# Local attention and mLSTM outputs interleaved with the stick-breaking units of a hybrid attention block

## What was changed

The stick and local stages become one stage. The units are ordered by pair of heads first, and each step of the local work stands behind a fixed unit, given by tables. The scores of a unit have one PSUM tile in place of two, since the local work needs three banks. GpSimd makes the differences of value rows in `project_view`, and they are stored in DRAM and loaded as such. The mLSTM decay weights are made in `window_and_states`. The products with `w_out` are a stage of their own, with a PSUM bank for each of 8 results, and the first two of eight pieces of `w_out` loaded ahead of it. The products with unread results are gone. The core of the diff:

```diff
+                def load_shift(h):
+                    sp.wait_ge(tok_out[h % 2], 32 * (h // 2 + 1))
+                    if h == 0:
+                        sp.wait_ge(stored["vs_zero"], 16)
+                    if h >= 2:
+                        sp.wait_ge(stored["steps"][h % 2], 16 * (h // 2))
+                    sp.dma_start(shift[h % 2][:], A["vs"][h * GROUP:(h + 1) * GROUP, :].rearrange("(t p) w -> p t w", p=P)).then_inc(shift_in[h % 2], 16)
+                def store_steps(h):
+                    sp.wait_ge(steps_made, h + 1)
+                    sp.dma_start(A["steps"][h * GROUP:(h + 1) * GROUP, :].rearrange("(t p) w -> p t w", p=P), shift[h % 2][:]).then_inc(stored["steps"][h % 2], 16)
...
+                    if 0 < g <= STEP_GROUPS:
+                        load_shift(g - 1)
+                    if 1 < g <= STEP_GROUPS + 1:
+                        store_steps(g - 2)
...
+                    if 0 < g <= STEP_GROUPS:
+                        h = g - 1
+                        pool.wait_ge(shift_in[h % 2], 16 * (h // 2 + 1))
+                        nc.gpsimd.tensor_tensor(shift[h % 2][:], shift[h % 2][:], tok[h % 2][:, :, VS_AT:], ALU.subtract).then_inc(steps_made, 1)
...
-KEY_TILES, KEY_RING = 4, 3
+KEY_TILES, KEY_RING = 4, 6
...
+    def load_block(self, queue, i):
+        a, n, b = i // KEY_BLOCKS, i % KEY_BLOCKS, i % KEY_RING
+        first = (KEY_BLOCKS - 1 - n) * KEY_BLOCK
         for part in range(2):
-            src = self.A["ks"][part].rearrange("(a p) t -> p a t", p=P)[:, :, block * KEY_BLOCK:(block + 1) * KEY_BLOCK]
-            queue.dma_start(self.keys[b][part].bitcast(F32), src).then_inc(self.kv_in[b], 16)
-        first = block * KEY_BLOCK
-        for dst, row in ((self.values[b], first + 1), (self.before[n % 2], first)):
-            queue.dma_start(dst[:], self.A["vs"][row:row + KEY_BLOCK, :].rearrange("(t p) w -> p t w", p=P)).then_inc(self.kv_in[b], 16)
+            queue.dma_start(self.keys[b][part].bitcast(F32), self.A["ks"][part][a * P:(a + 1) * P, first:first + KEY_BLOCK]).then_inc(self.kv_in[b], 16)
+        values = self.rows("vs", first + 1, a) if n == 0 else self.rows("steps", first, a)
+        queue.dma_start(self.values[b][:], values).then_inc(self.kv_in[b], 16)
...
+    def load_rows(self, queue):
+        for j in range(OWN):
+            tile = j * SEG + SEG - 1
+            rows = self.A["rows"][:, tile * P:(tile + 1) * P]
+            for dst, heads, count in ((self.arg[j], slice(0, ML_HEADS), P), (self.wq[j][:], slice(ML_HEADS, 2 * ML_HEADS), ML_DIM)):
+                queue.dma_start(dst, rows[heads, :].unsqueeze(0).to_broadcast([count, ML_HEADS, P])).then_inc(self.rows_in, 16)
...
+    def hide(self, pool, later):
+        pool.wait_ge(self.rows_in, 2 * OWN * 16)
+        pool.wait_ge(self.later_in, 16)
+        for arg in self.arg:
+            self.nc.gpsimd.tensor_tensor(arg, arg, later[:].unsqueeze(1).to_broadcast([P, ML_HEADS, P]), ALU.add).then_inc(self.hidden_later, 1)
+    def decay(self, act, cols):
+        for j, arg in enumerate(self.arg):
+            act.wait_ge(self.hidden_later, j + 1)
+            for h in range(ML_HEADS):
+                tile = j * SEG + SEG - 1
+                ins = self.nc.scalar.activation(arg[:, h, :], arg[:, h, :], ACT.Exp, scale=-1.0, bias=cols[:, tile, h:h + 1])
+            ins.then_inc(self.decayed, 1)
...
+    units = [(a, n, j) for a in range(PAIRS) for n in range(KEY_BLOCKS) for j in range(OWN - 1, (KEY_BLOCKS - 1 - n) // 2 - 1, -1)]
...
+    SCORES = {1: 0, 3: 1, 18: 2, 20: 3}
+    FRONT = {3: 0, 5: 1, 20: 2, 22: 3}
+    WEIGH = {6: (0, 1), 22: (2, 3)}
+    SUM = {9: 0, 10: 1, 25: 2, 26: 3}
+    SHARE = {9: 0, 11: 1, 25: 2, 27: 3}
+    P_TURN = {10: 0, 14: 1, 27: 2, 30: 3}
+    P_KEEP = {11: 0, 15: 1, 28: 2, 31: 3}
+    MIX_V = {12: 0, 16: 1, 29: 2, 32: 3}
+    WINDOW_Y = {14: 0, 18: 1, 31: 2, 34: 3}
+    M_SCORES = {6: 0, 12: 1, 17: 2, 23: 3}
+    DECAY = {8: 0, 14: 1, 19: 2, 25: 3}
+    M_OUT = {9: 0, 15: 1, 21: 2, 26: 3}
+    M_H = {11: 0, 17: 1, 23: 2, 28: 3}
+    M_SQUARE = {11: 0, 17: 1, 23: 2, 28: 3}
+    M_SUM = {13: 0, 19: 1, 25: 2, 30: 3}
+    M_ROOT = {22: (0, 1), 31: (2, 3)}
+    M_NORM = {24: 0, 27: 1, 32: 2, 33: 3}
+    M_TURN = {29: 0, 31: 1, 33: 2, 35: 3}
+    M_Y = {31: 0, 33: 1, 35: 2, 37: 3}
+    WQ = {5: 0, 7: 1, 10: 2, 13: 3}
...
+        z_ps, t_ps, o_ps = ps("z_ps", [P, HALVES, W]), ps("t_ps", [P, HALVES, KEY_TILES, P]), ps("o_ps", [P, OWN_TOKENS])
+        s_ps, m_ps = ps("s_ps", [P, SWA_KV, 512]), ps("m_ps", [P, H, P])
+        p_turn = s_ps[:, :, 0:3 * P].rearrange("p v (m q) -> p v m q", q=P)
+        xo, ky = s_ps[:, 0, 0:3 * P].rearrange("p (m q) -> p m q", q=P), m_ps[:, 0:3, :]
...
+                for dst, src in ((sink, "sinks"), (first_mask, "first_mask"), (eps, "eps")):
+                    sp.dma_start(dst[:], A[src]).then_inc(local_in, 16)
+                for i in range(3, LOADS):
+                    if i >= KEY_RING:
+                        sp.wait_ge(z_done, units_through(i - KEY_RING))
+                        sp.wait_ge(out_done, units_through(i - KEY_RING))
+                    inputs.load_block(sp, i)
+                    if i == KEY_BLOCKS:
+                        sp.wait_ge(steps_done, 1)
+                        inputs.load_older(sp, 1)
+                    if i == 3:
+                        heads.load_heads(sp)
+                    if i == 4:
+                        sp.dma_start(v1, A["tok"].rearrange("p (j c) w -> p j c w", c=SEG)[:, :, SEG - 1, :]).then_inc(v_in, 16)
+                sp.wait_ge(m_out, OWN)
+                for k, part in enumerate(heads.weight_parts()):
+                    sp.dma_start(part, A["w_out"][:, k, :]).then_inc(w_out_in, 16)
...
+                def weigh_window(j):
+                    act.wait_ge(front_step, front_at(j, LOWERED))
+                    nc.scalar.activation(p[j % 2][:], p[j % 2][:], ACT.Exp).then_inc(exped, 1)
+                    nc.scalar.activation(small[j][:, ES, :], small[j][:, ES, :], ACT.Exp).then_inc(exped, 1)
...
+                def root(j):
+                    act.wait_ge(m_summed, j + 1)
+                    nc.scalar.activation(m_small[j][:, RSTD, :], m_small[j][:, SS, :], ACT.Ln, scale=1.0 / D, bias=eps[:]).then_inc(rooted, 1)
+                    act.wait_ge(rooted, 2 * j + 1)
+                    nc.scalar.activation(m_small[j][:, RSTD, :], m_small[j][:, RSTD, :], ACT.Exp, scale=-0.5).then_inc(rooted, 1)
+                def share(j):
+                    act.wait_ge(sum_step, sum_at(j, INVERTED))
+                    for h in range(SWA_HEADS):
+                        ins = nc.scalar.activation(p[j % 2][:, h, :], p[j % 2][:, h, :], ACT.Copy, scale=small[j][:, RDEN, h:h + 1])
+                    ins.then_inc(shared, 1)
...
                     keep_turned(u)
                     take(u + 2)
+                    if u in WEIGH or u in M_ROOT:
+                        act.preload_act_table_set("natural_log_exp_and_others")
+                        for j in WEIGH.get(u, ()):
+                            weigh_window(j)
+                        for j in M_ROOT.get(u, ()):
+                            root(j)
+                        act.preload_act_table_set("sigmoid_and_others")
+                    if u in SHARE:
+                        share(SHARE[u])
+                    if u in P_KEEP:
+                        keep_p(P_KEEP[u])
+                    if u in M_SQUARE:
+                        square(M_SQUARE[u])
...
                     scores(u + 2)
                     if u:
                         output(u - 1)
+                    if u in SCORES:
+                        window_scores(SCORES[u])
+                    if u in M_SCORES:
+                        mlstm_scores(M_SCORES[u])
+                    if u in P_TURN:
+                        turn_p(P_TURN[u])
+                    if u in MIX_V:
+                        mix_values(MIX_V[u])
+                    if u in M_OUT:
+                        mlstm_out(M_OUT[u])
+                    if u in M_TURN:
+                        turn_h(M_TURN[u])
...
+                    lower = at(NEG).rearrange("p (j m) -> p j m", m=3).unsqueeze(3).to_broadcast([P, SWA_KV, 3, P])
+                    nc.vector.scalar_tensor_tensor(out=p[j % 2][:].rearrange("p (j m) k -> p j m k", m=3), in0=by_head, scalar=SC, in1=lower,
+                                                   op0=ALU.mult, op1=ALU.add).then_inc(front_step, 1)
...
+                def sum_window(j):
+                    at = lambda row: small[j][:, row, :]
+                    dve.wait_ge(exped, 2 * (j + 1))
+                    nc.vector.tensor_reduce(at(DEN), p[j % 2][:], AX.X, ALU.add).then_inc(sum_step, 1)
...
+                    if u in FRONT:
+                        front(FRONT[u])
+                    if u in DECAY:
+                        decay(DECAY[u])
+                    if u in SUM:
+                        sum_window(SUM[u])
+                    if u in M_H:
```

(144 more changed lines are left out.)

543 lines of the change are left out of this document (199 added, 344 removed).

## The computation

```python
y_a = _merge(_swa_attention(q_a, k_a, v_a, sinks)) * silu(za)    # 6 heads of 64, window of 2 chunks of 64
h_m = _mlstm(q_m, k_m, v_m, i_pre, f_pre)                        # 4 heads of 96, chunks of 64
y_b = _merge(_rmsnorm(h_m, g)) * sigmoid(om) * silu(zm)
# stick-breaking, 4 heads of 64, for each block of queries:
u = where(before, log_sigmoid(-z), 0)                            # z = q k^T * scale
rem = cumsum(u, reverse=True) - u
a = where(before, exp(log_sigmoid(z) + rem), 0);  o = a @ v
y_c = _merge(o) * silu(zs)
return x + concatenate([y_a, y_b, y_c]) @ w_out
```

## The kernel as it stood

| | |
|---|---|
| time, median of 3 runs | 981.56 us (978.88 to 1054.26) |
| the profiled execution's time | 980.96 us |
| its span, slowest core (core 0) | 979.1 us |
| spans of the 8 cores | 952.1 to 979.1 us |
| busy, share of the span | PE 89%, PEld 82%, DVE 54%, ACT 37%, POOL 6% |
| first and last slice (24.5 us each) of the 40: PE busy tenths | 4 and 6 |
| PE busy tenths of the slices from 857 to 906 us (36th and 37th) | 2, 8 |

### Profiler output for the unedited kernel

How to read it: one execution, slowest core, us unless ns; L and a number is a source line. 1 busy time by engine, 2 the same in 40 slices (tenths; PEclk the granted TensorE clock), 3 DMA queues, 4 the chain that set the end, 5 groups by cost and what they waited for, 6 DMA issues and landing times. The chain is left out here.

```text
span 979.1 us, 15033 instructions; the slowest of 8 cores (952.1 to 979.1 us)
## 1 busy us (share of the span) xinstructions
PE 874.1 (89%) x6332; PEld 798.3 (82%) x6332; DVE 529.1 (54%) x710; ACT 363.8 (37%) x546; POOL 63.5 (6%) x91
## 2 busy tenths in 40 slices
PE   4889999999999999999989999984786999928976
PEld 4879999999999999999978888984665777727755
DVE  4755576555676555676325633024675787536331
ACT  4433343334343334342234353120353556633220
POOL 1200000000000000000000000005132120011010
PEclk8999999999999999999999899987997999958978
DMA  6333322234222342222332245127968280060211
GB/s 185 120 109 108 97 87 88 94 108 137 77 74 79 109 140 97 85 70 83 119 100 86 84 133 179 76 67 266 315 186 282 87 165 7 5 93 20 61 46 43
DMA packets 62141, 106.89 MB, mean 109 GB/s; under 512 B 9525, under 2 KB 45242, under 8 KB 59130
## 3 DMA queue, kind: packets, MB, share of 16 engines
q1 hardware_dynamic: 62074, 105.93, 35.2%
HBM read 73.47 MB, written 29.03 MB: 105 GB/s over the span
## 5 line engine op out<-in xcount | busy, mean ns | idle before, releaser
L403 PE MATMUL a_chan_ps<-a_h_hi,a_wc_hi 128*128 128x256 f32 x640 | 187.1, 292 | 4.8 <-DVE a_h_lo L167 4.8
L404 PE MATMUL a_chan_ps<-a_h_lo,a_wc_hi 128*128 128x256 f32 x640 | 182.4, 285 | 0.0
L405 PE MATMUL a_chan_ps<-a_h_hi,a_wc_lo 128*128 128x256 f32 x640 | 182.3, 285 | 0.0
L417 PE MATMUL a_tok_ps<-a_wt_hi,a_h_hi 128*128 128x264 f32 (+1 forms) x512 | 158.8, 310 | 3.2 <-ACT a_tok L372 1.6
L419 PE MATMUL a_tok_ps<-a_wt_hi,a_h_lo 128*128 128x264 f32 (+1 forms) x512 | 158.2, 309 | 0.0
L418 PE MATMUL a_tok_ps<-a_wt_lo,a_h_hi 128*128 128x264 f32 (+1 forms) x512 | 158.1, 309 | 0.0
L403 PEld LDWEIGHTS a_chan_ps<-a_h_hi,a_wc_hi 128*128 128x128 f32 x640 | 123.9, 194 | 5.8 <-issue 5.2
L404 PEld LDWEIGHTS a_chan_ps<-a_h_lo,a_wc_hi 128*128 128x128 f32 x640 | 124.2, 194 | 0.4
L405 PEld LDWEIGHTS a_chan_ps<-a_h_hi,a_wc_lo 128*128 128x128 f32 x640 | 124.0, 194 | 0.0
L417 PEld LDWEIGHTS a_tok_ps<-a_wt_hi,a_h_hi 128*128 128x128 f32 x512 | 96.3, 188 | 4.0 <-ACT a_tok L372 1.8
L1117 DVE TENSOR_TENSOR_SCAN s_left<-s_stay,s_carry,s_zero 128x513 f32<-128x513 f32 x64 | 84.1, 1358 | 28.1 <-ACT s_stay L1014 28.0
(11 more groups left out here) (251 smaller groups left out, 1416.4 us busy)
## 6 DMA issues: line engine op xcount, KB each, us to landing
a_xt<-in_x_view SPq DMA_DIRECT2D x15, 1024.0 KB, 4.9
b_w_raw<-in_w_own SPq DMA_DIRECT2D x20, 512.0 KB, 4.1
i_k_space<-ks SPq DMA_DIRECT2D x16, 512.0 KB, 8.2
tok<-a_tok SPq DMA_DIRECT2D x16, 388.0 KB, 3.5
km<-a_km_tok SPq DMA_DIRECT2D x16, 384.0 KB, 3.2
r_v<-tok SPq DMA_DIRECT2D x3, 1552.0 KB, 16.1
r_km<-km SPq DMA_DIRECT2D x3, 1536.0 KB, 10.6
ks<-a_ks_hi SPq DMA_DIRECT2D x16, 256.0 KB, 2.2
```

What stands on the lines that cost most here:

```text
L403: nc.tensor.matmul(out, wc_hi[:, i, k, :], hi[:, k, :], start=(k == 0), stop=False)
L404: nc.tensor.matmul(out, wc_hi[:, i, k, :], lo[:, k, :], start=False, stop=False)
L405: mm = nc.tensor.matmul(out, wc_lo[:, i, k, :], hi[:, k, :], start=False, stop=(k == KC - 1))
L417: nc.tensor.matmul(out, hi[:, k, t], wt_hi[half][:, k, :], start=(k == 0), stop=False)
```

## A guess before measuring

Nothing changes up to about 713 us, where TensorE is full; then a joint stage of 157 us, projection of 60 us and a 4 us boundary make 221 in place of 266 us, giving 937 us, range 921 to 963 us.

## Measured

Run time went down by 3.3%.

The kernel after takes 948.57 us (median of 4 runs, 946.96 to 951.58) against 981.56 us: a ratio of 0.9672, 95% interval 0.9629 to 0.9715. It is 33.0 us, or 3.3%, faster. The profiled execution of after has a span of 949.8 us, on core 1; core 0, the slowest one before with 979.1 us, has 937.6 us.

What follows compares the result with a forecast made beforehand.

Steps and rivals of the forecast that it cites:

- Up to about 713 us nothing that sets the end changes: Before the last 266 us: TensorE is full there, new transfers and GpSimd subtractions have room, so no time changes.
- about 132 us, held by VectorE and TensorE together: Old stick units: undisturbed, VectorE is busy 16.2 and TensorE 20.0 of 20 us; the units take about 132 us.
- the wait near 740 us: Old stick stage, 740 to 760 us: about 8 us lost while transfers ran at 252 GB/s; the change removes it.
- the 80 scans, put at 108 us: VectorE in the stick units and joint stage: 80 scans at 1.36 us each, 108 us.
- Joint stage, 157 us predicted: Merged stick and local stage: 108 us scans, about 32 us local steps, plus start, end, table visits and waits: 157 us.
- 32 us of VectorE time: Joint stage: local steps take about 32 us on VectorE, estimated from their groups, largest the 768-element reductions at 0.95 us.
- The 17 us: Joint stage: remainder of the 157 us, for start, end, three ScalarE visits to its other table and some fixed-order waits.
- The projection, 60 us predicted: Final stage: 46 us projection, about 10 us first w_out pieces and splitting, 4 us last store: 60 us.
- 221 us for the end: Joint stage, projection and one boundary together: 221 in place of 266 us, 45 less.
- the 4 us set for a boundary: End of the kernel: one stage boundary of 4 us, added to the joint stage and projection.
- One more us each at most units: Joint stage: single score tile and fixed step places cause waits, slow w_out behind; ends near 975 us; within 2% 0.11.

## Afterwards

### Why the prediction was right in its sum for the end and wrong about what stands ahead of it

**The main cause of the gain.** The last two stages fell from 267.8 to 222.4 us (medians of 8 cores), by three parts of nearly one size. The units themselves became shorter: with every local step left out they took 132.4 us, against 146.9 us before. The local steps and the projection in series became shorter: with all local steps put behind the units, these steps and the projection took 182.5 + 54.7 - 132.4 = 104.8 us, against 120.9 us for the old local stage. There TensorE had waited 18.4 us for one load on core 0, a wait that is gone; that this is the cause of the 16.1 us is read from the traces and not isolated. And the steps were hidden: under the units they cost 34.3 us, behind them 50.1 us, and the kernel with them behind took 962.6 us against 948.6 us. The stage ahead of them ended 18.7 us later and took a part of the 45.4 us back, so that the kernel gained 33.0 us.

**"Up to about 713 us nothing that sets the end changes": this step failed.** The prediction let the new transfers have room. The own projection ended at 670.8 us in place of 652.1 us, a loss of 18.7 us in that profile, 14 us in two others with the same code up to there, and the largest miss. That the broadcast loads cause it is shown: with the eight loads of decay rows reading plain rows of the same size, the stage ended at 652.4 us and the kernel took 929.4 us. With 512 B packets from addresses of their own, in another tensor, it ended at 652.6 us and the kernel took 932.8 us. These loads, one row for all partitions, move at 33 GB/s and hold up the store of mq (the convolved mLSTM queries), for which SyncE waits. With the store put ahead of them the stage ended at 658.0 us and the kernel took 939.0 us. Whether the shared row is slow in any tensor was not tried. The price could have been read before: in the old stick stage a broadcast load of decay rows took 20.3 us for 256 KB, while transfers of 512 KB took 6.3 to 12.3 us.

The Trainium skill, "DMA: Bandwidth & Descriptors", Specifications, gives 512 B as the smallest transfer for full rate. The traces agree only roughly: with differing addresses, 512 B packets moved at 217 GB/s and 2 KB packets at 293 GB/s on core 0.

**The stick stage as "about 132 us, held by VectorE and TensorE together" was mis-sized.** It began at 702.0 us on the predicted core, not at 713, and took 148.1 us. The prediction counted only the wait near 740 us as loss. Missed was that some scans were held up: 1358 ns is the mean of many of 1.2 to 1.3 us and of four of 3.0 to 3.3 us, those that met a subtraction of GpSimd. The change takes these subtractions out of the stage but for two of half the size, and the 80 scans, put at 108 us, took 97.3 us. With w_out loaded later in the old kernel its stage fell by 4.8 us only, so that collision gives in sum a third of what the units gained.

The Trainium skill, "SBUF — State Buffer", section "Who interferes with whom", says that a VectorE instruction with two SBUF inputs contends with a GpSimd instruction that reads SBUF. The traces agree for a TENSOR_TENSOR: the product of qk by rstd took 2.56 us before and 3.25 us after on core 0, where GpSimd now adds the mask at the same time. The scan has two such inputs too, and its 3.32 us beside a subtraction against 1.17 us with GpSimd done agree.

**Joint stage, 157 us predicted, 166.7 us measured.** The local steps were put at 32 us of VectorE time; they cost 34.3 us, so this term was near. The rest was that the units alone take 132.4 us and not the 125 us that the sum left for them: 108 us of scans and 17 us for start, end, table visits and waits. With every local step left out the scans took 98.3 us on core 0, so some 34 us were not scans; VectorE waited 25.1 us for ScalarE's sigmoid before them. The 17 us was the term that was too small, and the scans' being too large hid half of it.

**The projection, 60 us predicted, 55.7 us measured.** A half tile of 24 products took 5.44 us, as the 5.7 us read from the old end had said, and the first pieces of w_out and their splitting cost the 10 us that were set for them: on core 1 the first product starts at 903.6 us, 10.3 us after the wait of 7.9 us for the load began.

**The sum.** That 221 us for the end came so near the 222.4 us measured is in part luck: the joint stage was 9.7 us longer, the projection 4.3 us shorter, and the 4 us set for a boundary lie within the measured stages. On core 0 the prediction had 266 us for the end and 221 us after; measured from the start of the stick stage it was 277.1 and 220.4 us. The end so gained 56.7 us and not 45, and the start took 15.2 us back, on that core. The predicted 937 us was 11.6 us too low because the two misses did not cancel on the slowest core, another one, whose units began at 725.5 us.

**"One more us each at most units", the way to no gain,** did not come: on core 0 TensorE's waits for ScalarE to free the one score tile came to 1.2 us in the whole stage, with the local steps and without them.

### What to carry to other kernels

A load moved to an earlier, idle stretch is not free: ask what it stands in front of in its queue, and who waits for that. A broadcast load that makes all partitions read one short row of DRAM deserves its own price; here 1.8 MB of it held a queue for 39 us. When a long stage shrinks by interleaving, measure it also with the steps in series: here more than half of the gain had other sources. And look at a group's single instructions before its mean is taken as the cost of one: a mean of 1358 ns stood here for scans of 1.2 and of 3.3 us.

### What was not expected of the hardware

Reading the same 512 B row for 128 partitions moved 33 GB/s with the DMA engines busy for 0.20 of the time, against 217 GB/s for the same packets from different addresses of another tensor.

While these transfers ran, TensorE stopped in the own projection on six of the eight cores for 2.9 to 11.7 us, with no wait that the profile shows. The pause did not appear with packets from different addresses. The traces tell what it waited for. The profile's DMA queue of kind "instruction" brings a packet of 16 KB every now and then. Core 0, its transfers in a window of before, 626 to 628 us, and of after, 649 to 651 us:

```profile
q8 instruction: 1, 0.02, 3.0%
```

```profile
q8 instruction: 1, 0.02, 3.1%
```

Before, and in the runs with plain rows or with addresses of their own, the first packet after 610 us starts between 623 and 630 us on every core, and TensorE does not pause. After the change it starts at 639.3 to 656.9 us. The two cores on which it started by 639.7 us had no pause, and on the other six TensorE went on 1.3 to 1.4 us after the packet had ended. So it waited for instructions that came late beside the broadcast loads, as far as traces show it: no run moved this packet alone. The pause did not lengthen the kernel here, as the store of mq landed later than TensorE's last product on every core.

GpSimd's subtraction and VectorE's scan hold each other up: a scan that began during a subtraction took 3.32 us in place of 1.17 us and ended 1.08 us after it, and the subtraction, begun near the end of the scan ahead, took 2.72 us in place of 2.37 us.
